# Decoder step on one core: the sample stage with 128-row stationary operands and eight moving columns

## Chip, core and metric

The program runs on one core of one Trainium2 chip. The metric is the device time of one execution in microseconds, as the median over runs. Before the change it is 1843.23 us over 3 runs (1843.18 to 1850.88). TensorE's clock has two levels, 1.2 and 2.4 GHz; the profile gives them as a granted clock of 0.50 and 1.00.

## The reference, cut to what matters

One step of a hybrid causal decoder for a prompt of 1024 tokens and 8 samples of one new token each. Each sample has 512 cached keys in 4 pages of 128. The change concerns the attention of the samples (group A, 8 heads of 64):

```
k_idx_all = concat([cache_idx_k[page_table], k_idx])           # 512 + 1 keys of 64
s  = einsum('bthd,bsd->bths', q_idx, k_idx_all) * 64 ** -0.5
sc = einsum('bths,bth->bts', relu(s), w_idx * 8 ** -0.5)        # 8 index heads -> one score per key
_, idx = top_k(sc, 128)
kg, vg = the chosen keys and values (cached pages, or the new token's own)
logits = einsum('bthd,btkhd->bthk', q, kg) * 64 ** -0.5 + bias(q_pos - key_pos)
att    = einsum('bthk,btkhd->bthd', softmax(logits), vg)
```

The kernel doesn't gather: it takes logits for all 513 keys, adds -1e30 where a key isn't among the chosen, and goes on with all of them. After the samples come the 1024 prompt tokens with the same kind of sparse attention, the output projection, a cross-attention and a convolutional FFN.

## The kernel before, in words

All five engines have programs written out by hand, with semaphores between them; what stands in an engine's program is its order. A float32 product on TensorE is recorded as two pairs of a weight load (LDWEIGHTS) and a MATMUL. A transpose through `tr` (line 2020) is one pair.

The work runs in this order: normalisation and the combined input projection (25 slots of 128 columns); during it VectorE and ScalarE search, bit by bit, for the prompt's top-k thresholds, and VectorE then turns the scores into masks and raises `masked` (line 1617). Then comes the sample stage on TensorE (lines 2198 to 2274), then the prompt's attention in 64 items (8 blocks of queries by 8 heads, from line 2277), then the rest.

The sample stage of before, in TensorE's order:

- Index scores (L2203 to L2225). For each sample four turns of its index keys (`s_idx_pages`, 128 keys by 64), one product with the 8 index queries stationary and 512 keys moving (L2219), and one that weighs the 8 heads and adds them into a row per sample (`combine`, L2203). ScalarE copies the turned keys (L1108) and applies the relu (L1114) between.
- Keys (L2228 to L2243). For each of 32 pages four turns of `s_k_page`, and four products of `s_q_heads` (128 by 64 stationary, zero but for one sample's 8 columns) with the turned page (128 keys moving), L2241. All samples add into one tile of 64 rows by 512 keys. ScalarE copies each turned page (L1119).
- The new tokens' own logits (L2247), the mask and the position bias (L2255, L2256), the softmax on VectorE and ScalarE (L1513 to L1523, L1121 to L1124), turns of the probabilities.
- Values (L2263, L2267). 32 products with 64 columns of probabilities stationary and 512 value columns moving, all added into one tile of 64 by 512; a copy, four turns, and 8 small copies that pick each head's own 64 columns into `s_att` (L1531).

SyncE issues all loads of this stage from one queue, one at a time: per page a read of the page number (L665) and the DMA (L692 for keys, L685 for values). Four buffers of keys and four of values go round. Its last loads here wait for `s_att`: the position bias tile `bt` and the prompt's values `v` (2 MB), which were written to memory earlier.

VectorE has a depthwise convolution of 31 taps to do for the prompt beside this: 124 steps of 512 columns (L1632, L1635), which `TAPS_SAMPLE` (32, 24, 20) lays around the sample stage's VectorE work and `TAPS_IN` (a number for each block) into the attention's items. GpSimd does 62 steps of the same convolution (`tap_step`), 36 of them behind `masked` and before it waits for `bt`; from `bt` it makes `nb`, which the attention's blocks 2 to 7 read.

Of the kernel before, what the change touches and what calls it, by code (L numbers as in the profile page):

```python
# [24 lines left out]
P = 128  # L25
# [194 lines left out]
TAPS_SAMPLE, TAPS_IN = (32, 24, 20), (0, 0, 1, 1, 1, 1, 1, 1)  # L220
# [29 lines left out]
N_ITEMS, N_LATE, N_PAGES, N_SV = len(ITEMS), sum(1 for b, _ in ITEMS if b >= 4), DB * NPG, DB + 1  # L250


def build(nc, a, o):
# [187 lines left out]
    wsel = rc.take("wsel", [NH, DB, DB])  # L441
    rself = rc.take("s_relu_self", [NH, DB])
    r = rh.again()
# [6 lines left out]
    rsm = [r.take(f"s_relu{i}", [NH, KEYS]) for i in range(2)]  # L450
    assert kis_at + 8 * S <= r.at - rh.start
# [5 lines left out]
    qbd = r.take("s_q_heads", [P, CT, DB * 64])  # L457
    spT = r.take("s_probsT", [P, DB * (NPG * 64 + NH)])
# [10 lines left out]
    vpg += [rw.again(4096).take("s_v_pages2", [P, NPG, DA]), rh.again(kis_at).take("s_v_pages3", [P, NPG, DA])]  # L469
# [86 lines left out]
    kip_in = [sem(f"kip_in{i}") for i in range(4)]  # L556
# [4 lines left out]
    si_t, si_c, si_s, si_r, si_w = (sem("si_" + x) for x in "tcsrw")  # L561
# [70 lines left out]
    def _(sp):  # L632
# [48 lines left out]
        def v_pages(b):  # L681
            if b == 2:
                sp.wait_ge(w_lo, SLOT_O + 1)
            for q in range(NPG):
                sp.dma_start(vpg[b % 4][:, q, :], A["cache_v"][0, bass.ds(page(NPG * b + q), 1)].rearrange("a p h d -> p (a h d)")).then_inc(v4_in[b % 4], 16)  # L685

        for r in range(2):
            sp.wait_ge(kv_out[r], 64)
        for i in range(DB * NPG):
# [18 lines left out]
        sp.dma_start(v_[:, :, :], o["v_prompt"][0, 0].rearrange("(t p) h d -> p t (h d)", p=P)).then_inc(v_in, 16)  # L708
# [46 lines left out]
    def _(pool):  # L755
# [3 lines left out]
        pool.memset(wsel[:, :, :], 0.0).then_inc(wsel_ok, 1)  # L759
# [39 lines left out]
        pool.memset(qbd[:, :, :], 0.0)  # L799
        pool.memset(spT[:, :], 0.0).then_inc(qbd_z, 1)  # L800
# [67 lines left out]
    def _(act):  # L868
# [171 lines left out]
        for kind, i in order_of_w_in():  # L1040
            if kind == "gemm":
                pass
            elif kind == "evict":
# [4 lines left out]
                if i == 3 * 4 + 2:  # L1048
                    act.wait_ge(in_c, 15)
                    act.wait_ge(wsel_ok, 1)  # L1050
                    flat = wsel[:, :, :].rearrange("h b c -> h (b c)")
                    act.activation(flat[:, 0:64:9], kw[64:72, S:T], ACT.Copy, scale=R8).then_inc(wsel_ok, 1)
# [42 lines left out]
        act.activation(rself[:, :], ps[0:NH, 4, 0:DB], ACT.Relu, scale=DH ** -0.5).then_inc(si_r, 1)  # L1095
        for b in range(DB + 1):
            if b == 4:
                act.wait_ge(in_c, 3 * NIN)
                act.wait_ge(qbd_z, 1)
                for m in range(CT):  # L1100
                    for e in range(2):
                        ins = act.activation(qbd[64 * e:64 * e + 64, m, 2 * m + e:DB * 64:64 + NH], qx[64 * e:64 * e + 64, m, S:T], ACT.Copy)
                ins.then_inc(qbd_ok, 1)
            if b < DB:
                act.wait_ge(si_t, b + 1)
                if b >= 2:
                    act.wait_ge(si_s, b)
                act.activation(kis[b % 2][:, :], ps[0:DH, b % 2, :], ACT.Copy).then_inc(si_c, 1)  # L1108
            if b >= 1:
                n = b - 1  # L1110
                act.wait_ge(si_s, n + 2)
                if n >= 2:
                    act.wait_ge(si_w, n - 1)
                act.activation(rsm[n % 2][:, 0:PAST], ps[0:NH, 2 + n % 2, :], ACT.Relu, scale=DH ** -0.5).then_inc(si_r, 1)  # L1114
        for n in range(DB * NPG):
# [3 lines left out]
            act.activation(kpt[n % 2][:, :, :], ps[:, n % 2, :].rearrange("p (m n) -> p m n", m=CT), ACT.Copy).then_inc(sk_c, 1)  # L1119
        act.wait_ge(sb_t, 1)  # L1120
# [5 lines left out]
        act.wait_ge(qbd_z, 1)  # L1126
        for q in range(NPG):
            act.activation(spT[:, :].rearrange("p (b x) -> p b x", b=DB)[:, :, q * 64:q * 64 + NH],
                           ps[:, 0, q * 64:(q + 1) * 64].rearrange("p (b h) -> p b h", b=DB), ACT.Copy)
        act.activation(pdT[:, :], ps[0:8, 1, 0:64], ACT.Copy).then_inc(sp_c, 1)  # L1130
        act.wait_ge(sv_t, DB)
        act.activation(adds[:, 0:DA], ps[0:64, 2, :], ACT.Copy).then_inc(sl_c, 1)
# [277 lines left out]
    def _(dve):  # L1410
# [273 lines left out]
        dve.wait_ge(in_c, 3 * (NIN - 1))  # L1684
        dve.wait_ge(aux_c, AUX_CONV)
        dve.wait_ge(conv_out, 48)
        taps(TAPS_SAMPLE[0])
# [328 lines left out]
    def _(pe):  # L2016
# [184 lines left out]
        def combine(n):  # L2201
            pe.wait_ge(si_r, n + 2)
            pe.matmul(ps[0:DB, 6, :], wsel[:, n, :], rsm[n % 2][:, 0:PAST], start=(n == 0), stop=(n == DB - 1)).then_inc(si_w, 1)  # L2203

        pe.wait_ge(si_c, 1)
        for b in range(DB):
            mm = pe.matmul(ps[0:NH, 4, b:b + 1], qis[:, b, :], kws[0:DH, b:b + 1], start=True, stop=True)
        mm.then_inc(si_s, 1)
        for b in range(DB):
            pe.wait_ge(kip_in[b // 2], 16 * 2 * NPG)  # L2210
            if b >= 2:
                pe.wait_ge(si_c, b)
            for q in range(NPG):
                mm = tr(ps[0:DH, b % 2, q * P:(q + 1) * P], kip[:, NPG * b + q, :])
            mm.then_inc(si_t, 1)
            pe.wait_ge(si_c, b + 2)
            if b >= 2:
                pe.wait_ge(si_r, b)
            pe.matmul(ps[0:NH, 2 + b % 2, :], qis[:, b, :], kis[b % 2][:, :], start=True, stop=True).then_inc(si_s, 1)  # L2219
            if b == 1:  # L2220
                pe.wait_ge(si_r, 1)
                for n in range(DB):
                    pe.matmul(ps[0:DB, 7, 0:1], wsel[:, n, :], rself[:, n:n + 1], start=(n == 0), stop=(n == DB - 1))
            if b >= 1:
# [494 lines left out]
```

## Time and profile before

| | us |
|---|---|
| median of 3 runs | 1843.23 |
| profiled execution, device time | 1848.77 |
| its span (first to last instruction) | 1847.0 |
| TensorE busy in the span | 1678.3 (91%) |
| VectorE busy | 1106.0 (60%) |
| GpSimd busy | 787.1 (43%) |
| ScalarE busy | 656.4 (36%) |

The profile's chain of work that ended last, followed back from the last instruction, is TensorE for 81% of the span, "issue" (an engine that waits for nothing that the profile shows) and VectorE for 5% each. A busy time is the union of an engine's instructions in the records; matmuls overlap there, so that a TensorE that is shown busy throughout may still be loading weights for most of the time. "PEld" is the weight load, shown apart.

### The profile page before, as it was taken

To read this page: it belongs to the slowest core of one execution; us is meant where nothing else is said; L and a number is where in the kernel's file an instruction comes from. 1 tells how busy PE (TensorE), PEld (TensorE's weight loads), DVE (VectorE), ACT (ScalarE), POOL (GpSimd) and SP (SyncE) were. 2 spreads that over 40 slices of the span, in tenths; PEclk is the share of its full clock that TensorE was granted. 3 is DMA by queue.
4 is the path that set the end of the run, shared out by engine and by line. 5 is a ranking of instruction groups with operands and counts; after the bars stand their busy time and mean duration, and the time that the engine had idled before them with its cause. 6 is when DMAs were issued, how large, how long until landed. Compare 5 with 4: busy or idle time off the path is not lost.

```text
span 1847.0 us, 27778 instructions
## 1 busy us (share of the span) xinstructions
PE 1678.3 (91%) x10191; PEld 1532.3 (83%) x10191; DVE 1106.0 (60%) x1818; ACT 656.4 (36%) x1436; POOL 787.1 (43%) x439
## 2 busy tenths in 40 slices
PE   5479999999898799968999789999999999999998
PEld 3379889997372578758898689999999999999998
DVE  0463689999964477655764774455455455455466
ACT  4334568582221565341333343132032032122123
POOL 0412124423997388528631124344344334434431
PEclk9689999999697799979997889999999999999999
DMA  7301122222253200224431011111111111111112
GB/s 256 103 18 41 46 58 67 58 76 78 66 163 91 69 1 1 66 84 114 126 110 40 2 45 58 47 48 45 48 54 37 57 47 41 52 46 47 47 39 97
DMA packets 150722, 119.61 MB, mean 65 GB/s; under 512 B 11108, under 2 KB 132188, under 8 KB 150322
## 3 DMA queue, kind: packets, MB, share of 16 engines
q1 hardware_dynamic: 140437, 111.15, 19.7%
q10 hardware_dynamic: 10157, 6.67, 1.2%
q8 instruction: 90, 1.47, 0.3%
q14 instruction: 38, 0.31, 0.1%
HBM read 102.46 MB, written 16.00 MB: 64 GB/s over the span
## 4 chain that ended last, share of the span: by engine, by line
PE 81%; issue 5%; DVE 5%; ACT 4%; POOL 2%; DMA 2%; SPq 1%; ACTq 0%; DVEq 0%; POOLq 0%
PE ps L2028 57%; PE ps L2020 5%; PE ps L2321 3%; PE ps L2303 3%; PE ps L2267 2%; POOL w_lo L772 1%; PE ps L2609 1%; PE ps L2241 1%; PE ps L2045 1%; PE ps L2128 1%; PE ps L2203 1%; PE ps L2219 1%; PE ps L2129 1%; POOL w_hi L770 1%; PE ps L2457 1%
## 5 line engine op out<-in xcount | busy, mean ns | idle before, releaser
L2028 PE MATMUL ps<-h_hi,w_hi 128*128 128x344 f32 (+3 forms) x1784 | 581.3, 326 | 25.6 <-POOL w_lo L772 10.6
L2028 PE MATMUL ps<-h_lo,w_hi 128*128 128x344 f32 (+3 forms) x1784 | 575.5, 323 | 0.0
L2028 PE MATMUL ps<-h_hi,w_lo 128*128 128x344 f32 (+3 forms) x1784 | 575.2, 322 | 0.0
L770 POOL TENSOR_SCALAR w_hi<-w_raw 128x1024 fp32r<-128x1024 f32 (+1 forms) x125 | 141.0, 1128 | 872.9 <-PE ps L2028 693.3
L2028 PEld LDWEIGHTS ps<-h_hi,w_hi 128*128 128x128 f32 (+1 forms) x1784 | 338.4, 190 | 33.8 <-DVE xT L1752 12.6
L2028 PEld LDWEIGHTS ps<-h_lo,w_hi 128*128 128x128 f32 (+1 forms) x1784 | 338.5, 190 | 2.6
L2028 PEld LDWEIGHTS ps<-h_hi,w_lo 128*128 128x128 f32 (+1 forms) x1784 | 338.6, 190 | 0.4
L772 POOL TENSOR_TENSOR w_lo<-w_raw,w_hi 128x1024 fp32r<-128x1024 f32 (+1 forms) x125 | 334.2, 2674 | 10.4
L1955 DVE TENSOR_TENSOR xT<-xT,ps 128x344 f32<-128x344 f32 x240 | 123.0, 513 | 152.7 <-PE ps L2028 152.1
L1936 DVE SCALAR_TENSOR_TENSOR up_conv<-up,fw,up_conv 128x1024 f32<-128x1024 f32 x44 | 61.2, 1391 | 205.7 <-ACT upl L1380 205.7
L2028 PE MATMUL ps<-g_hi,w_hi 128*128 128x344 f32 (+2 forms) x528 | 169.7, 321 | 3.2 <-DVE xT L1955 3.2
L2028 PE MATMUL ps<-g_lo,w_hi 128*128 128x344 f32 (+2 forms) x528 | 169.8, 322 | 0.0
L2028 PE MATMUL ps<-g_hi,w_lo 128*128 128x344 f32 (+2 forms) x528 | 169.7, 321 | 0.0
L816 POOL TENSOR_TENSOR conv_sum_p<-conv_sum_p,conv_product_p 128x1024 f32<-128x1024 f32 x58 | 136.9, 2360 | 4.8
L1389 ACT ACTIVATE g_hi<-up_conv 128x1032 fp32r<-128x1032 f32 x22 | 23.5, 1066 | 321.5 <-DVE up_conv L1946 316.2
L1377 ACT ACTIVATE up<-ps 128x344 f32<-128x344 f32 (+1 forms) x132 | 61.7, 468 | 203.0 <-PE ps L2028 104.8
L2028 PEld LDWEIGHTS ps<-g_hi,w_hi 128*128 128x128 f32 x528 | 99.9, 189 | 3.5 <-DVE xT L1955 3.5
L1577 DVE TENSOR_SCALAR_CACHE_REDUCE hits<-sc,th_cand,th_less 128x768 uint8<-128x768 f32 (+1 forms) x124 | 100.9, 870 | 1.1
L2028 PEld LDWEIGHTS ps<-g_hi,w_lo 128*128 128x128 f32 x528 | 99.9, 189 | 0.0
L2028 PEld LDWEIGHTS ps<-g_lo,w_hi 128*128 128x128 f32 x528 | 99.7, 189 | 0.0
L1635 DVE SCALAR_TENSOR_TENSOR ps<-u,cw,ps 128x512 f32<-128x512 f32 x116 | 87.4, 754 | 2.5
L1378 ACT ACTIVATE up_conv<-ps,fw 128x344 f32<-128x344 f32 (+1 forms) x132 | 85.9, 651 | 0.0
(365 smaller groups left out, 2731.9 us busy)
## 6 DMA issues: line engine op xcount, KB each, us to landing
w_raw<-in_w_up SPq DMA_DIRECT2D x44, 512.0 KB, 3.7
w_raw<-in_w_in SPq DMA_DIRECT2D x24, 512.0 KB, 3.6
w_raw<-in_w_o SPq DMA_DIRECT2D x24, 512.0 KB, 4.0
w_raw<-in_w_down SPq DMA_DIRECT2D x22, 512.0 KB, 3.7
s_k_page<-in_cache_k SPq DMA_DIRECT2D x32, 256.0 KB, 2.8
s_v_pages<-in_cache_v SPq DMA_DIRECT2D x32, 256.0 KB, 2.9
x_spill<-xT SPq DMA_DIRECT2D x1, 4128.0 KB, 12.5
x_tok<-in_x_prompt SPq DMA_DIRECT2D x2, 2048.0 KB
```

What stands on the lines that cost most here:

```text
L770: pool.tensor_scalar(view(wh), view(wr), 1.0, 0.0, ALU.mult, ALU.add).then_inc(w_hi, 1)
L772: pool.tensor_tensor(view(wl), view(wr), view(wh).bitcast(F32), ALU.subtract).then_inc(w_lo, 1)
L816: self_.link(pool.tensor_tensor(yp[:, 0:w], yp[:, 0:w], yx[:, 0:w], ALU.add))
L1377: act.activation(e[:, 2 + t0:2 + t1], src, ACT.Copy)
L1378: ins = act.activation(y_[:, cols], src, ACT.Identity, scale=fw[:, 2, bass.ds(tile, 1)], bias=fw[:, 3, bass.ds(tile, 1)])
L1577: dve.tensor_scalar(hit(b), srow(b), col(cand, b), col(less, b), ALU.is_ge, ALU.add, accum_out=col(cnt, b)).then_inc(th_cnt, 1)
L1635: dve.scalar_tensor_tensor(out=acc if j else y[:, m, t0:t0 + 512], in0=u[:, m, j + t0:j + t0 + 512], scalar=cw[:, CT * j + m:CT * j + m + ...
L1936: dve.scalar_tensor_tensor(out=y_[:, 0:S], in0=e[:, 1:1 + S], scalar=w(1), in1=y_[:, 0:S], op0=ALU.mult, op1=ALU.add)
L1955: dve.tensor_tensor(xT[:, m, cols], xT[:, m, cols], ps[:, DOWN_BANKS[n % 5], 0:CH], ALU.add).then_inc(res_c, 1)
L2020: return pe.transpose(out, in_, ident[q:q + n, q:q + n])
L2028: mm = pe.matmul(out, view(w)[:, k, m0:m0 + m], x(k), start=(k == 0 and q == 0), stop=(k == ktiles - 1 and q == 2))
L2303: mm = pe.matmul(ps[:, 6 + b % 2, h * DH:(h + 1) * DH], pt[n % 2][:, k, :], v_[:, k, h * DH:(h + 1) * DH], start=(k == 0), stop=(k == b))
```

## The change

What it does, by parts:

- Index scores. The turned keys of a page (64 by 128 keys) are now stationary and the 8 index queries of the sample move: 32 products instead of 8, with 128 keys in the rows of the output and 8 columns each. The relu is one instruction over all 256 columns; the weights of the heads are spread over 128 rows by one product with ones; VectorE multiplies and adds over the heads (`sample_scores`), and TensorE turns the four tiles back (`index_scores`, between the fourth and fifth key page).
- Keys. The turned page is stationary (128 by 128) and the 8 columns of the sample's `s_q_heads` move; the logits come with keys in the rows and are turned back at the end (one copy and five turns more). The new tokens' own logits go ahead of the page loop, with one stationary column and eight moving.
- Values. 128 by 128 tiles of a value page are stationary, the 8 columns of probabilities move: for each sample four column tiles by (one self product and four pages). The result is already laid out by heads; the copy and the four turns after it go.
- VectorE. The scores and the top-k come right behind the masks, then the sample's taps, 4 taps, the softmax, 24 taps; 96 taps instead of 48 go into the attention's items.
- Loads. No wait for the key and value write-backs ahead of the key pages; `v` goes into the key loop behind page 11; six buffers of values instead of four, so that six samples' values are asked for in the key loop; `bt` waits for the turned probabilities instead of `s_att`.
- GpSimd no longer clears two large tiles ahead of its taps.

```diff
-TAPS_SAMPLE, TAPS_IN = (32, 24, 20), (0, 0, 1, 1, 1, 1, 1, 1)
+TAPS_SAMPLE, TAPS_IN = (4, 24), (1, 1, 1, 1, 2, 2, 2, 2)
...
@@ SyncE: loads
-        for r in range(2):
-            sp.wait_ge(kv_out[r], 64)
         for i in range(DB * NPG):
             if i >= 4:
                 sp.wait_ge(sk_t, i - 3)
             sp.dma_start(kpg[i % 4][:, :], ...).then_inc(k_in[i % 4], 16)
             if i == 3 * NPG - 1:
+                for r in range(2):
+                    sp.wait_ge(kv_out[r], 64)
                 sp.wait_ge(si_t, DB)
+                sp.wait_ge(masked, 1)
+                sp.dma_start(v_[:, :, :], o["v_prompt"]...).then_inc(v_in, 16)
             if i == 4 * NPG - 1:
-                sp.wait_ge(si_w, DB)
-            if i % NPG == NPG - 1 and i // NPG < 4:
+                sp.wait_ge(si_w, 1)
+            if i % NPG == NPG - 1 and i // NPG < 6:
                 v_pages(i // NPG)
-        for b in range(4, DB):
-            sp.wait_ge(sv_t, b - 3)
-            v_pages(b)
-        sp.wait_ge(s_att, 1)
+        sp.wait_ge(sp_t, 1)
         sp.dma_start(bt[:, :, :], toeplitz).then_inc(bt_in, 16)
-        for r in range(2):
-            sp.wait_ge(kv_out[r], 64)
-        sp.dma_start(v_[:, :, :], o["v_prompt"]...).then_inc(v_in, 16)
+        for b in range(6, DB):
+            sp.wait_ge(sv_t, b - 5)
+            v_pages(b)
...
@@ VectorE
+        def sample_scores():
+            dve.wait_ge(si_r, 1)
+            dve.tensor_tensor(rsw[:, :], rself[:, :], wT[:, :], ALU.mult).then_inc(si_d, 1)
+            dve.wait_ge(si_r, 2)
+            weights = ps[:, 3, 0:64].rearrange("p (b h) -> p b h", b=DB)
+            for q in range(NPG):
+                of = slice(q, DB * NPG, NPG)
+                ins = dve.tensor_tensor(sps[:, of, :], srl[:, of, :], weights, ALU.mult)
+            self_.link(ins)
+            dve.tensor_reduce(ssT[:, :, :].rearrange("p q b -> p b q"), ..., AX.X, ALU.add).then_inc(si_d, 1)
...
-        taps(TAPS_SAMPLE[0])
-        sample_taps()
-        sample_top_k()
-        taps(TAPS_SAMPLE[1])
-        sample_softmax()
-        taps(TAPS_SAMPLE[2])
+        sample_scores()
+        sample_top_k()
+        sample_taps()
+        taps(TAPS_SAMPLE[0])
+        sample_softmax()
+        taps(TAPS_SAMPLE[1])
         sample_heads()
...
@@ TensorE: index scores, keys, values
+        pe.matmul(ps[:, 3, 0:64], ones[0:NH, :], wdiag[:, :, :].rearrange("k b h -> k (b h)"), start=True, stop=True)
...
-            pe.matmul(ps[0:NH, 2 + b % 2, :], qis[:, b, :], kis[b % 2][:, :], start=True, stop=True).then_inc(si_s, 1)
+                for q in range(NPG):
+                    at = (NPG * n + q) * NH
+                    mm = pe.matmul(ps[:, 2, at:at + NH], kis[n % 2][:, q * P:(q + 1) * P], qis[:, n, :], start=True, stop=True)
...
+        def index_scores():
+            pe.wait_ge(si_d, 1)
+            pe.matmul(ps[0:DB, 7, 0:1], rsw[:, :], ones[0:NH, 0:1], start=True, stop=True)
+            pe.wait_ge(si_d, 2)
+            for q in range(NPG):
+                mm = tr(ps[0:DB, 6, q * P:(q + 1) * P], ssT[:, q, :])
+            mm.then_inc(si_w, 1)
...
                 for m in range(CT):
-                    mm = pe.matmul(ps[0:64, 4, q * P:(q + 1) * P], qbd[:, m, b * 64:(b + 1) * 64], kpt[(n - 1) % 2][:, m, :], ...)
+                    mm = pe.matmul(ps[:, 4, at:at + NH], kpt[(n - 1) % 2][:, m, :], qbd[:, m, b, :], ...)
...
-        pe.matmul(ps[0:64, 2, :], pdT[:, :], ksm[:, 1, :], start=True, stop=False)
         for b in range(DB):
-            pe.wait_ge(v4_in[b % 4], 64 * (b // 4 + 1))
-            for q in range(NPG):
-                mm = pe.matmul(ps[0:64, 2, :], spT[:, (b * NPG + q) * 64:(b * NPG + q + 1) * 64], vpg[b % 4][:, q, :], ...)
+            pe.wait_ge((v4_in + pages_in)[b], 64 if b < 4 else 16 * 2 * NPG + 64)
+            for m in range(CT):
+                out, cols = ps[:, 7, 256 + (m * DB + b) * NH:256 + (m * DB + b + 1) * NH], slice(m * P, (m + 1) * P)
+                pe.matmul(out, ksm[:, 1, cols], pdT[:, b * NH:(b + 1) * NH], start=True, stop=False)
+                for q in range(NPG):
+                    mm = pe.matmul(out, vpg[b % 6][:, q, cols], spT[:, q * 64 + b * NH:q * 64 + (b + 1) * NH], start=False, stop=(q == NPG - 1))
             mm.then_inc(sv_t, 1)
-        for m in range(CT):
-            mm = tr(ps[:, 7, 256 + m * 64:256 + (m + 1) * 64], adds[:, m * P:(m + 1) * P])
```

## Rows read from the trace of the kernel before

**Rows 1.** By stages: span, busy time (instructions) of each engine, granted clock, DMA, GB/s.

```profile
450.10:489.80 39.70, 34.25 (x97) 6.34 (x97) 38.02 (x45) 10.39 (x25) 32.06 (x20) 0.59 0.17 56
489.80:550.00 60.20, 55.00 (x388) 43.51 (x388) 49.79 (x82) 19.12 (x32) 57.21 (x34) 0.93 0.59 175
550.00:565.50 15.50, 9.23 (x78) 6.33 (x76) 5.04 (x10) 3.37 (x10) 14.77 (x9) 0.58 0.00 0
565.50:598.00 32.50, 32.39 (x66) 9.54 (x66) 13.61 (x18) 0.04 (x1) 22.89 (x14) 0.88 0.44 130
598.00:600.50 2.50, 0.46 (x4) 0.33 (x4) 1.30 (x8) 2.45 (x5) 0.00 (x0) 0.98 0.00 0
600.50:612.10 11.60, 2.62 (x9) 1.74 (x9) 0.82 (x7) 2.31 (x9) 5.57 (x3) 0.50 0.82 272
```

**Rows 2.** The chain that ended last, in order: start, us, what.

```profile
455.16 0.47 PE ps L2223 x16
...
491.73 1.90 PE ps L2241 x8
493.62 1.05 PE ps L2020 x4
...
541.13 0.59 PE ps L2020 x4
541.72 1.02 PE ps L2241 x8
...
550.03 4.49 PE ps L2247 x64
...
567.50 30.44 PE ps L2267 x64
...
601.03 11.01 DMA v<-out_v_prompt
```

**Rows 3.** Instructions in time, TensorE, the later cross-attention (4 moving columns).

```profile
966.26 2.84 PE L2457 MATMUL ps<-x_sprobsT,x_v 128*128 128x4 f32 x24
973.65 6.99 PE L2457 MATMUL ps<-x_sprobsT,x_v 128*128 128x4 f32 x32
```

**Rows 4.** One line's instructions: min/median/max ns, first and last start.

```profile
L2457 PE MATMUL ps<-x_sprobsT,x_v x64: 252/354/375, 966.3 to 980.3; 128*128 128x4 f32 x64
```

**Rows 5.** Windows as in rows 1, around two stretches of few moving columns.

```profile
549.90:552.60 2.70, 2.70 (x50) 2.70 (x47) 0.00 (x0) 0.00 (x0) 2.60 (x2) 1.00 0.00 0
552.60:554.40 1.80, 1.80 (x19) 1.80 (x18) 0.00 (x0) 0.00 (x0) 1.72 (x2) 0.50 0.00 0
966.30:969.00 2.70, 2.70 (x27) 2.70 (x25) 2.60 (x5) 2.55 (x7) 0.00 (x0) 1.00 0.17 47
973.70:980.30 6.60, 6.60 (x34) 6.60 (x33) 3.87 (x8) 2.97 (x10) 0.00 (x0) 0.50 0.00 0
```

**Rows 6.** SyncE's issues in time.

```profile
450.88 3.66 SPq L692 DMA_DIRECT2D s_k_page<-in_cache_k  x4
455.30 3.60 SPq L685 DMA_DIRECT2D s_v_pages<-in_cache_v  x4
```

**Rows 7.** ScalarE and VectorE, groups by form: busy us, mean ns, idle before.

```profile
L1119 ACT ACTIVATE s_kT<-ps 128x512 f32<-128x512 f32 x32 | 19.1, 598 | 42.7 <-PE ps L2020 42.7
...
L1635 DVE SCALAR_TENSOR_TENSOR ps<-u,cw,ps 128x512 f32<-128x512 f32 x71 | 53.6, 755 | 2.5
...
L1509 DVE MAX8 s<-s_scores 8x8 f32<-8x513 f32 x16 | 10.9, 682 | 0.5
```

**Rows 8.** VectorE in time: the last mask.

```profile
460.73 0.69 DVE L1616 TENSOR_SCALAR sc<-sc 128x1024 f32<-128x1024 f32 x1
```

**Rows 9.** Windows as in rows 1: the attention's blocks 1 and 4.

```profile
619.70:631.80 12.10, 10.69 (x65) 7.72 (x65) 5.00 (x20) 8.69 (x27) 0.00 (x0) 0.95 0.01 2
...
665.70:687.70 22.00, 22.00 (x153) 17.80 (x152) 16.62 (x50) 13.67 (x27) 19.00 (x11) 1.00 0.01 1
```

**Rows 10.** GpSimd in time; in brackets its idle time before and what ended it.

```profile
606.45 2.35 POOL L838 TENSOR_TENSOR nb<-bt,sc 128x1024 f32<-128x1024 f32 x1 [16.86 <-DMA bt<-toep_d]
```

More of the change, by code:

```diff
@@ L248 @@
 ITEMS = [(b, h) for b in range(NB) for h in range(NH)]
-N_ITEMS, N_LATE, N_PAGES, N_SV = len(ITEMS), sum(1 for b, _ in ITEMS if b >= 4), DB * NPG, DB + 1
+N_ITEMS, N_LATE, N_PAGES, N_SV = len(ITEMS), sum(1 for b, _ in ITEMS if b >= 4), DB * NPG, DB
 def build(nc, a, o):
@@ L449, in build @@
     kis = [r.take(f"s_idxT{i}", [DH, PAST]) for i in range(2)]
-    rsm = [r.take(f"s_relu{i}", [NH, KEYS]) for i in range(2)]
-    assert kis_at + 8 * S <= r.at - rh.start
+    srl = r.take("s_relu", [P, DB * NPG, NH])
+    sps = r.take("s_products", [P, DB * NPG, NH])
+    ssT = r.take("s_scores_T", [P, NPG, DB])
+    r = rh.again(CT * 4 * T)
     ssc = r.take("s_scores", [DB, KEYS])
@@ L455, in build @@
     kpt = [r.take(f"s_kT{i}", [P, CT, P]) for i in range(2)]
-    qbd = r.take("s_q_heads", [P, CT, DB * 64])
-    spT = r.take("s_probsT", [P, DB * (NPG * 64 + NH)])
+    slT = r.take("s_logits_T", [P, NPG * 64])
+    slf = r.take("s_logits_self", [1, 64])
+    r = rh.again(CT * 4 * T + 2 * NH * 2 * P * 4)
+    spT = r.take("s_probsT", [P, NPG * 64])
     pd = r.take("s_self_prob", [64, 8])
@@ L554, in build @@
     block = ctx.enter_context(nc.Block())
-    kip_in = [sem(f"kip_in{i}") for i in range(4)]
+    pages_in = [sem(f"pages_in{i}") for i in range(4)]
     srb_in, srb_ok, qbd_ok = sem("srb_in"), sem("srb_ok"), sem("qbd_ok")
@@ L1094, in _ @@
         act.wait_ge(si_s, 1)
-        act.activation(rself[:, :], ps[0:NH, 4, 0:DB], ACT.Relu, scale=DH ** -0.5).then_inc(si_r, 1)
-        for b in range(DB + 1):
-            if b == 4:
+        act.wait_ge(si_t, 1)
+        act.activation(rself[:, :], ps[0:NH, 3, 64:64 + DB], ACT.Relu, scale=DH ** -0.5).then_inc(si_r, 1)
+        for b in range(DB):
+            act.wait_ge(si_t, b + 1)
+            if b >= 2:
+                act.wait_ge(si_s, b)
+            act.activation(kis[b % 2][:, :], ps[0:DH, b % 2, :], ACT.Copy).then_inc(si_c, 1)
+            if b == 3:
                 act.wait_ge(in_c, 3 * NIN)
@@ L2208, in _ @@
         mm.then_inc(si_s, 1)
-        for b in range(DB):
[L2210 to L2218, printed above, removed]
-            pe.matmul(ps[0:NH, 2 + b % 2, :], qis[:, b, :], kis[b % 2][:, :], start=True, stop=True).then_inc(si_s, 1)
[L2220 to L2224, printed above, removed]
-                combine(b - 1)
@@ L2226, in _ @@
[L2226 to L2228 removed]
+        for b in range(DB + 1):
+            if b < DB:
+                pe.wait_ge(pages_in[b // 2], 16 * 2 * NPG)
+                if b >= 2:
+                    pe.wait_ge(si_c, b)
+                for q in range(NPG):
+                    mm = tr(ps[0:DH, b % 2, q * P:(q + 1) * P], kip[:, NPG * b + q, :])
+                mm.then_inc(si_t, 1)
+            if b >= 1:
+                n = b - 1
+                pe.wait_ge(si_c, n + 2)
+                for q in range(NPG):
+                    at = (NPG * n + q) * NH
+                    mm = pe.matmul(ps[:, 2, at:at + NH], kis[n % 2][:, q * P:(q + 1) * P], qis[:, n, :], start=True, stop=True)
+                mm.then_inc(si_s, 1)
```

103 lines of the change are left out of this document (49 added, 54 removed).

## The prediction

> **What bounds the kernel now.** I read the granted clock and the stages first, then the chain of waits, then the instructions that the change resembles. The sample stage, from the end of the input projection to the first values of the prompt's attention, is 162 us of the span [rows 1]. In each of its stages TensorE ends last: it is busy for 34.3 of 39.7 us in the index scores, 55.0 of 60.2 in the key pages and 32.4 of 32.5 in the values. Only the last stretch, 11.6 us, is a wait for a load: the chain shows 11.0 us for `v` [rows 1, 2]. The reader is to see the clock beside this: 0.59 in the index scores, 0.93 in the key pages, 0.88 in the values. So TensorE's own pace sets this stage, and what the change makes of the clock counts as much as what it makes of the instructions.
>
> A key page costs 1.05 us for four turns and 1.90 for four products (eight pairs) at a clock of 0.50, and 0.59 + 1.02 at 1.00 [rows 2]: 2.95 and 1.61 us. Both include the short gaps where TensorE hands a page to ScalarE, whose copy of 598 ns fits beside it [rows 7].
>
> **What a pair costs with 128 stationary columns and few moving.** This kernel has that shape already, in the cross-attention: 128 by 128 stationary, 4 columns moving. 24 pairs take 2.84 us at a clock of 1.00 and 32 take 6.99 at 0.50 [rows 3, 5]. Less one instruction's own 0.25 and 0.35 us [rows 4] that is (2.84 - 0.25)/23 = 0.113 us and (6.99 - 0.35)/31 = 0.214 us a pair. A pair of the key loop now takes 1.02/8 = 0.128 and 1.90/8 = 0.238 [rows 2]. So eight moving columns in place of 128 save next to nothing, because the weight load takes the pair's place. And the values get 320 such pairs (8 samples by 4 column tiles by 5 products, two pairs each) for the 64 of before.
>
> The Trainium skill ("TensorE: Matmul & The Clock Gate", section "LDWEIGHTS (loading the stationary operand)") gives a load P/1.2 ns for P columns, so 107 ns for 128, whatever the clock. At 1.00 the trace agrees (0.113); at 0.50 it shows 0.214, and the measurement decides. By the page the 320 pairs would cost 34 us, by the row 68.
>
> **What the clock does.** In the same cross-attention the clock was 1.00 until 969.0 and 0.50 in the next such stretch, with TensorE and its loads busy throughout both [rows 5]. The same shows behind the key loop: the self logits, with one moving column, start at 1.00 and are at 0.50 after 2.7 us, again without a gap [rows 5]. Ahead of both falls the engine did pairs with one and with four moving columns. The key loop of before runs at 0.93 in the mean, with pairs of 128 moving columns [rows 1, 2]; the change makes these eight and leaves four turns a page as they are. So the new loop stands nearer to the two stretches that fell. I take the index stage to fall to 0.50 some 4 us in (the mean of 0.59 puts the fall of before about 7 us in, [rows 1]), and the key loop and the values to stay at 0.50.
>
> **The sum, against the profiled execution (1848.8 us).**
>
> 1. Index scores. Now 39.7 us [rows 1]. New: 0.9 us of small products, then eight samples, each with four turns and eight pairs, as one key page: two at 1.61, six at 2.95. 0.9 + 3.2 + 17.7 = 21.8, so -17.9.
> 2. New tokens' logits. 4.5 us behind the loop [rows 2] go. The 64 pairs ahead of it load one column: between 0.47/16 = 0.03 us (8 by 8, [rows 2]) and 0.214 a pair, 1.9 to 13.7; I take 1.9, the nearest row being the one with the small load. The turn back of the scores, five pairs more at 1.05/4 each, is 1.3. Together -1.3.
> 3. Key pages. 32 by 2.95 = 94.4 for 60.2 [rows 1, 2]: +34.2. The lower bound is twelve loads a page at 0.214 with every gap closed, 2.57 us or -12.2; the upper one is a late page, below.
> 4. Behind the loop: two copies (at most 0.6 us [rows 7], and 0.2) and five turns (1.3): +2.1. Mask, bias and softmax stay as they are.
> 5. Values. 320 by 0.214 = 68.5 for 32.5 [rows 1]: +36.0. At 1.00 they would be 36.2, so even then no gain.
> 6. Copy and turns behind the values. 2.5 us [rows 1], of which 8 small copies of about 0.17 stay: -1.1.
> 7. The wait for `bt` and `v`. It goes; what stays is the way from the first scores to the first product with `v`, two items of 12.1/8 = 1.5 us [rows 9]: 3 for 11.6, so -8.6.
> 8. 48 more taps of 0.755 us [rows 7] in the attention. In block 1 VectorE is idle for 7.1 of 12.1 us, in block 4 for 5.4 of 22.0 [rows 9], and each gets eight taps, 6.0 us. Free in total, 36 if all of it is on the path; I take +3, for block 4 and for the taps that stand before an item's own work in blocks 0 and 1.
>
> The sum is +46.4, so 1895.2. The profiled execution stands 5.5 us above the median of the runs; beside that it is 1890.
>
> **What I cost at nothing.** The top-k: 16 maxima of 0.68 us [rows 7] and as many replacements, some 25 us on VectorE, start when page 4 is reached and end long before the loop does. The masks end at 461.4 [rows 8], before the new index scores; behind the waiting `sample_scores` stand only the sample's own work and the taps, and GpSimd needs `masked` alone. The new step ahead of the bit search (64 columns) delays `masked` by less than half a us, which GpSimd's slack takes up: it has its 36 taps done at 589.6 and waits 16.9 us for `bt` [rows 10]; in the forecast `bt` lands at about 590 and the attention starts at about 652. The cleared tiles don't matter for the same reason, since GpSimd waits for `masked` behind them. SyncE: four pages take 4.4 us to issue [rows 6], so a group of four keys and four values takes 8.8, under the 11.8 that TensorE takes for four pages at 0.50; the 2 MB of `v` sit behind page 11 and take some 11 us of transfer [rows 2], in which page 12 could come a few us late: 0 to +8, taken as 0. `bt`, and behind it the values of samples 6 and 7, wait for the turned probabilities; they are due 50 us later, after six samples of 8.6 us.
>
> **The rivals.**
>
> *The clock holds (faster).* If turns alone keep the clock at 1.00 from the index stage on, everything turns. Place: the key loop; it decides as soon as a page passes at 1.6 us. Index scores 0.9 + 8 by 1.61 = 13.8 (-25.9); key pages then wait for SyncE, 4 by 1.61, 20 by 2.2 (a key and a value issue each, [rows 6]), 8 by 1.61, 63.3 (+3.1); item 4 falls to +1.5, values +3.7 and the rest as above: -25.6, so 1823, or 1818 beside the median. For it: the key loop of before ran at 0.93 with the same turns [rows 1]. Against it: both stretches of rows 5. 5%.
>
> *The clock holds until the key loop's end and falls in the values.* They have no turns between their pairs. At 0.214 a pair they add 32.3 to the case above: 1850 beside the median, no change. Against it the index scores of before, at 0.59 with turns between [rows 1]. 6%.
>
> *Loads don't slow with the clock.* [...] An index sample or page at 0.50 is then 1.05 + 8 by 0.113 + 0.35 of gaps = 2.3: index 17.9 (-21.8), pages 73.6 (+13.4), values +3.7: -10.6, 1833 beside the median. Rows 3 speak against it directly. 3%.
>
> *The taps come onto the path.* All 48, +33 on the forecast: 1922. Speaks for it block 4, where VectorE has no more idle time than it gets; against it that blocks 5 to 7 are longer still. 4%.
>
> **How the numbers follow.** The forecast has 81%: 1890, from 1870 (shorter gaps in the loop, the fall of the clock three us later, no tap on the path) to 1908 (late pages, more taps on the path). With the other cases outside, a range of 1866 to 1908 holds the time 8 times in 10. Within 0.5% (9 us; what runs of this kernel can tell) means 1834 to 1852. Faster: the clock holds, loads that don't slow, and 1% for the unnamed, 9%. The same: the second rival, 6%. Slower: the rest, 85%.
>
> **What would show it.** In the profile of the changed kernel: the pairs of the value products 0.21 us apart and some 68 us in all; a clock of 0.50 from a few us into the index scores to the first blocks of the attention; key pages 2.6 to 3 us apart; no wait for `bt` or `v` ahead of the attention; GpSimd's `nb` no longer waiting for `bt`. A clock of 1.00 in the key loop, or value pairs at 0.11 us, would make the prediction wrong; VectorE ending last in block 4 by more than a few us would make it too low.

## The result and the profile after

The changed kernel takes 1891.55 us in the median of 4 runs (1886.61 to 1892.19), the kernel before 1843.2 beside it (4 runs, 1840.48 to 1850.88): a ratio of 1.025 with a 95% interval of 1.0214 to 1.0285. It is slower, by about what the sum said. The profiled execution took 1891.11 us with a span of 1888.9, against 1847.0 before: 41.9 us to be found.

The same stages as in [rows 1], now with the new tokens' logits (469.2 to 470.9) as one of their own: span, then busy time (instructions) of TensorE, its weight loads, VectorE, ScalarE and GpSimd, granted clock, DMA share, GB/s.

```profile
450.40:469.20 18.80, 18.18 (x116) 15.62 (x117) 10.62 (x12) 6.66 (x19) 9.02 (x7) 0.70 0.42 118
469.20:470.90 1.70, 1.70 (x66) 1.66 (x65) 1.04 (x5) 0.64 (x2) 1.60 (x2) 0.50 0.00 0
470.90:553.70 82.80, 80.07 (x391) 79.35 (x390) 31.58 (x63) 19.11 (x32) 78.80 (x45) 0.50 0.55 178
553.70:566.10 12.40, 5.91 (x18) 2.55 (x18) 4.74 (x9) 3.72 (x10) 11.77 (x8) 0.50 0.01 2
566.10:640.70 74.60, 74.52 (x320) 72.88 (x320) 16.70 (x24) 2.38 (x4) 34.63 (x20) 0.50 0.14 43
640.70:642.10 1.40, 0.00 (x0) 0.00 (x0) 1.30 (x8) 0.00 (x0) 0.00 (x0) 0.50 0.00 0
642.10:645.50 3.40, 2.44 (x9) 1.86 (x10) 2.42 (x9) 1.15 (x5) 0.00 (x0) 0.50 0.00 0
...
645.40:830.60 185.20, 175.31 (x1081) 134.60 (x1080) 148.33 (x373) 94.93 (x208) 110.60 (x60) 0.93 0.10 32
```

The last row is the prompt's attention, from its first product with `v` to the sums of the layer norm behind it; before, that stretch was this:

```profile
612.10:787.30 175.20, 167.93 (x1081) 130.65 (x1081) 117.04 (x327) 94.86 (x205) 116.51 (x64) 0.97 0.07 23
```

Beside the predicted terms, in us of the profiled executions:

| stage | before | after | measured | predicted |
|---|---|---|---|---|
| index scores | 39.7 | 18.8 | -20.9 | -17.9 |
| new tokens' logits and the stretch behind the loop | 15.5 | 1.7 + 12.4 | -1.4 | -1.3 + 2.1 |
| key pages | 60.2 | 82.8 | +22.6 | +34.2 |
| values | 32.5 | 74.6 | +42.1 | +36.0 |
| behind the values | 2.5 | 1.4 | -1.1 | -1.1 |
| wait for `bt` and `v` | 11.6 | 3.4 | -8.2 | -8.6 |
| attention (taps) | 175.2 | 185.2 | +10.0 | +3 |
| all else | 1509.8 | 1508.7 | -1.1 | 0 |
| span | 1847.0 | 1888.9 | +41.9 | +46.4 |

The reader is to see three things in the rows. The clock: 0.70 in the index scores, then 0.50 in every stage to the attention, where before the key pages ran at 0.93 and the values at 0.88 [rows 1]. TensorE is busy for 74.52 of the values' 74.60 us, and its weight loads for 72.88 of them. And 320 instructions stand where 66 stood.

How the clock fell, in two windows (the values of a line in the order given above), with TensorE busy without a gap on both sides:

```profile
454.00:458.00 4.00, 4.00 (x33) 3.37 (x32) 3.93 (x5) 2.35 (x8) 0.00 (x0) 1.00 0.82 233
458.00:462.00 4.00, 4.00 (x20) 3.50 (x20) 3.23 (x4) 1.62 (x5) 0.60 (x1) 0.50 0.80 232
```

33 instructions in 4 us at 1.00, 20 at 0.50: what is mostly weight loads slows nearly with the clock. The instructions in time (start, us, line, operands, count, in brackets the idle time before and what ended it) show the new tokens' logits, one key page that came late, and the first two groups of values:

```profile
469.16 1.75 PE L2248 MATMUL ps<-s_q_heads,kT 128*1 128x8 f32 x64
...
502.75 1.11 PE L2035 MATMUL ps<-ident,s_k_page 128*128 128x128 f32 x4 [2.72 <-DMA s_k_page<-in_cache_k]
503.66 1.71 PE L2264 MATMUL ps<-s_q_heads,s_kT 128*128 128x8 f32 x8
505.22 1.09 PE L2035 MATMUL ps<-ident,s_k_page 128*128 128x128 f32 x4
506.11 1.71 PE L2264 MATMUL ps<-s_q_heads,s_kT 128*128 128x8 f32 x8
...
566.13 0.59 PE L2289 MATMUL ps<-s_self_probT,ksm 8*128 8x8 f32 x2 [0.57 <-ACT s_self_probT L1134]
566.65 1.88 PE L2291 MATMUL ps<-s_probsT,s_v_pages 128*128 128x8 f32 x8
568.46 0.59 PE L2289 MATMUL ps<-s_self_probT,ksm 8*128 8x8 f32 x2
568.98 1.88 PE L2291 MATMUL ps<-s_probsT,s_v_pages 128*128 128x8 f32 x8
```

A key page takes 506.11 - 503.66 = 2.45 us, not 2.95: 1.56 for the eight pairs of its products and 0.89 for the four of its turns. One page waits 2.72 us for its load. A group of ten value pairs takes 568.46 - 566.13 = 2.33 us, so 0.233 a pair.

GpSimd no longer waits for `bt`. The instruction that waited 16.86 us [rows 10] now follows its predecessor at once:

```profile
588.02 2.34 POOL L824 TENSOR_TENSOR conv_sum_p<-conv_sum_p,conv_product_p 128x1024 f32<-128x1024 f32 x1
590.44 2.34 POOL L846 TENSOR_TENSOR nb<-bt,sc 128x1024 f32<-128x1024 f32 x1
```

### The profile page after: what moved, and what is told of

Same layout as the page of the kernel before. It is cut to its first block, busy times and chain, and to the rows that moved or that the text cites. A ratio compares the mean times of both kernels' runs of the same rounds, so it can differ in the third digit from the quotient of the medians.

```text
span 1888.9 us, 28320 instructions
## 1 busy us (share of the span) xinstructions
PE 1730.1 (92%) x10470; PEld 1638.0 (87%) x10470; DVE 1101.2 (58%) x1824; ACT 652.3 (35%) x1428; POOL 783.1 (41%) x437
## 4 chain that ended last, share of the span: by engine, by line
PE 54%; issue 5%; DVE 3%; POOL 2%; ACT 1%; DMA 1%; DVEq 0%; POOLq 0%; ACTq 0%
PE ps L2043 42%; PE ps L2035 3%; PE ps L2340 3%; PE ps L2322 3%; PE ps L2628 1%; POOL w_lo L782 1%; PE ps L2476 1%; DMA w_raw<-in_w_o 1%; POOL w_hi L780 0%; DVE c_h L1799 0%; PE ps L2359 0%; PE ps L2442 0%; PE ps L2375 0%; PE ps L2420 0%; PE ps L2467 0%
```

## The experiments

My theory: a pair of 128 stationary and 8 moving columns costs its weight load, a load slows with the clock, and such pairs, one behind the other, keep the clock at 0.50 where the products of before brought it back. The rivals: the clock in a stage comes from the stage ahead of it; the key loop is slow by its loads; the attention is longer because it starts at 0.50. The first four kernels ran on one chip beside the kernel before (1846.13 us, 13 runs).

### The values of before put back

```diff
+pe.matmul(ps[0:64, 2, :], pdT[:, :], ksm[:, 1, :], start=True, stop=False)
 for b in range(DB):
-    for m in range(CT):
-        pe.matmul(out, ksm[:, 1, cols], pdT[:, b * NH:(b + 1) * NH], start=True, stop=False)
-        for q in range(NPG):
-            mm = pe.matmul(out, vpg[b % 6][:, q, cols], spT[:, q * 64 + b * NH:q * 64 + (b + 1) * NH], ...)
+    for q in range(NPG):
+        mm = pe.matmul(ps[0:64, 2, :], spT[:, (b * NPG + q) * 64:(b * NPG + q + 1) * 64], vpg[b % 5][:, q, :], ...)
...
```

> The changed kernel with the value products of before put back (64 padded probability columns stationary, 512 value columns moving, the result copied and turned), five buffers for values. Theory A, the products with eight moving columns cost what a weight load costs at a clock of 0.50, and 512 moving columns bring the clock back to 1.00: the value stage takes 32 to 35 us for 74.6, the clock rises within some 8 us of its start, copy and turns behind it cost 1.1 us more; 1891.5 - 42 + 1.5 = 1851 us (1846 to 1856). Rival B, the clock is low because of what came before it (the key loop) and stays at 0.50 through this stage too: 33 products at twice 0.98 us, 65 us, so about 1883.

Measured: 1846.51 us (10 runs, 1840.98 to 1851.98), a ratio to the kernel before of 1.0005 (0.9987 to 1.0023). Windows of the key pages, the values and the attention:

```profile
472.40:555.20 82.80, 80.06 (x391) 79.35 (x390) 32.60 (x63) 19.10 (x32) 78.70 (x46) 0.50 0.53 165
...
568.70:601.00 32.30, 32.30 (x66) 9.62 (x66) 16.55 (x22) 0.00 (x0) 30.86 (x18) 0.88 0.45 130
...
607.00:788.00 181.00, 171.07 (x1081) 130.58 (x1081) 148.23 (x373) 94.91 (x208) 110.45 (x60) 0.96 0.07 23
```

The values take 32.3 us at 0.88, although the key loop ahead of them ran at 0.50 throughout. The clock is the stage's own: the rival is out, it asked for 65 us. The time is 5 us under the expectation. In the profile the attention is 4.2 us shorter than in the changed kernel as well, and the stretch behind it, whose code no edit touches, 6.5 (293.7 for 300.2); both differ between executions of one kernel too (below).

### The keys of before put back

```diff
-    mm = pe.matmul(ps[:, 4, at:at + NH], kpt[(n - 1) % 2][:, m, :], qbd[:, m, b, :], ...)
+    mm = pe.matmul(ps[0:64, 4, q * P:(q + 1) * P], qbd[:, m, b * 64:(b + 1) * 64], kpt[(n - 1) % 2][:, m, :], ...)
...
```

> The changed kernel with the key products of before put back (padded queries stationary, 128 keys moving, self logits behind the loop), five buffers for values. Theory A, 128 moving columns beside the turns bring the clock back to 1.00 within the loop: the loop takes 62 to 66 us for 82.8 (SyncE's issues then set its pace), the tail 15.5 for 12.4; the values stay at 0.50 and 74.6 us; 1891.5 - 19 + 3 = 1875 (1868 to 1881). Rival B, the slower loop comes from its loads (v and value pages issued between key pages) and not from the products: the loop stays at 80 us or more and the time at 1890 to 1895.

Measured: 1878.07 us (4 runs), ratio 1.017 (1.0139 to 1.02). The key pages and the values:

```profile
471.20:537.10 65.90, 57.21 (x395) 45.45 (x394) 31.54 (x68) 19.79 (x34) 62.81 (x35) 0.90 0.67 208
...
553.40:627.90 74.50, 74.49 (x320) 72.90 (x320) 16.68 (x23) 2.36 (x4) 49.70 (x28) 0.50 0.19 57
```

The loop is back at 0.90 with the loads of the changed kernel in it, but for one sample's values, so the loads aren't what made it 82.8 us. Behind the loop the clock falls, at 539.2, as it does in the kernel before (552.6 [rows 5]). There the values brought it back; the changed values don't, and take 74.5 us: again the stage's own products decide.

### Both put back, the rest as changed

> The changed kernel with key and value products of before put back; index scores, the order of the loads and the taps stay as changed; four buffers for values. Theory A, index scores -21 us and the wait for bt and v -8 are real gains that the two products hid: 1843.2 - 21 + 3 (key loop at SyncE's pace) - 8 + 4 to 10 (taps in the attention) = 1821 to 1827. Rival B, the gain of the index stage only moves the wait to the key pages, which load no earlier: 1835 to 1843.

Measured: 1824.48 us (4 runs), ratio 0.989 (0.986 to 0.9921), faster than either kernel. Windows of index scores, key pages, values, the wait ahead of the attention, and the attention; below them what TensorE waited for in the key pages (us in total, times, longest):

```profile
451.60:470.00 18.40, 17.93 (x115) 15.38 (x115) 11.90 (x11) 6.48 (x18) 11.77 (x9) 0.71 0.43 121
470.00:534.20 64.20, 56.88 (x396) 45.31 (x395) 32.05 (x68) 19.75 (x34) 61.12 (x34) 0.90 0.62 197
...
549.10:580.60 31.50, 31.49 (x66) 9.43 (x66) 16.56 (x22) 0.00 (x0) 29.94 (x18) 0.91 0.56 167
...
583.20:586.10 2.90, 1.55 (x9) 1.17 (x10) 2.24 (x9) 1.62 (x6) 2.80 (x2) 0.92 0.00 0
586.10:767.10 181.00, 170.98 (x1081) 130.46 (x1081) 148.32 (x373) 94.88 (x208) 128.31 (x70) 0.96 0.08 25
```

```profile
PE ps L2036 <- DMA s_k_page<-in_cache_k: 7.3, 2, 5.0
```

The index scores keep their gain (18.4 for 39.7) and the wait keeps its own (2.9 for 11.6). Of the 30 us that these give, 4.0 go in the key loop, which waits 7.3 us for two pages (5.2 for three in the kernel before), and 5.8 in the attention.

### The taps of before put back

```diff
-TAPS_SAMPLE, TAPS_IN = (4, 24), (1, 1, 1, 1, 2, 2, 2, 2)
+TAPS_SAMPLE, TAPS_IN = (4, 72), (0, 0, 1, 1, 1, 1, 1, 1)
```

> The changed kernel with the distribution of taps of before (76 taps beside the sample stage, six fewer a block in the attention). Theory A, the attention's +10 us are VectorE's additional taps, half of it by a fall of the clock that they bring about in block 6: 1891.5 - 10 = 1881 (1879 to 1884), with 72 taps (54 us) hidden beside the 75 us of values. Rival B, the attention is longer because it starts at a clock of 0.50 after the values: no change, 1890 to 1893.

Measured: 1878.58 us (4 runs), ratio 1.0177 (1.0143 to 1.021) for the changed kernel's 1.025, which is 13 us. The attention, and below it how the attention of the kernel before began:

```profile
648.00:823.00 175.00, 167.33 (x1082) 129.98 (x1081) 117.10 (x327) 95.58 (x208) 110.61 (x60) 0.98 0.07 23
```

```profile
612.10:620.90 8.80, 8.80 (x34) 7.34 (x35) 1.93 (x12) 4.14 (x18) 6.02 (x4) 0.50 0.00 1
```

It is 175.0 us, as before. Its clock is 0.50 at its start, until 655.4, but so is that of the kernel before, until 620.9. So the start isn't what differs, and rival B is out; what a start at 0.50 costs no run shows. The +10.0 come in two parts. Where the clock held until the last 4 us of the attention, 48 more taps make 181.0 (the kernels with the values and with both put back), +5.8. Between the two kernels with both products put back (one with the taps of before, below), counted from the last product with `v` of a block to that of the next, 2.3 of it lie in block 4 and 2.9 in blocks 5 to 7. In the changed kernel the clock falls at 816.4 already, in this gap, in which TensorE waits for VectorE's copy of the turned probabilities:

```profile
814.79 0.27 PE L2035 MATMUL ps<-ident,logits 128*128 128x128 f32 x1
816.77 1.08 PE L2035 MATMUL ps<-ident,logits 128*128 128x128 f32 x4 [1.71 <-DVE probsT L1716]
```

The rest of the attention then runs at half the clock: 185.2, another 4.2. I had the gap down as the cause. But the same gap stands in the kernel with both products put back, and there the clock stays at 1.00 for more than 5 us behind it, until 763.1:

```profile
757.38 0.63 PE L2036 MATMUL ps<-ident,logits 128*128 128x128 f32 x4 [1.71 <-DVE probsT L1717]
```

```profile
757.40:763.00 5.60, 4.73 (x40) 4.40 (x40) 0.80 (x2) 0.60 (x1) 3.39 (x2) 1.00 1.09 343
```

So the gap alone doesn't explain the early fall. The kernel with the loads put back (below) took 181.0 us for its attention in one profile, with the fall at 826.3, and 183.4 in another, with the fall at 822.9: one program, two times. Why the clock falls earlier in one execution than in another stays open.

### A higher clock beside the same value pairs

24 single-pass products of 512 columns, which nothing reads, stand ahead of the values, and 4 in each group, between the new token's product and the pages'. This kernel, the next two and the first under "What the experiments point to" ran on one chip, beside 1849.65 us for the kernel before.

```diff
+pe.wait_ge(w_lo, SLOT_O + 1)
+for _ in range(24):
+    pe.matmul(ps[:, 4, :], wh[1][:, 0:P], wh[1][:, 0:512], start=True, stop=True)
 pe.wait_ge(sp_c, 1)
...
     pe.matmul(out, ksm[:, 1, cols], pdT[:, b * NH:(b + 1) * NH], start=True, stop=False)
+    for _ in range(4):
+        pe.matmul(ps[:, 4, :], wh[1][:, 0:P], wh[1][:, 0:512], start=True, stop=True)
...
```

> The changed kernel with work added that nothing reads: 24 products of 512 columns (single pass, w_hi on both sides) ahead of the values, 4 such products ahead of each of the 32 groups of value pairs. The value pairs themselves are unchanged. Theory A, their 0.21 us is the clock's doing: the added columns bring the clock to 1.00 and hold it, the pairs stand 0.11 us apart, a group's ten pairs take 1.1 to 1.25 us for 2.33; with 4 by 0.23 us added a group the stage is some 65 to 70 us behind a start of some 10 us, so the time is 1885 to 1900. Rival B, a pair of 128 stationary and 8 moving columns takes 0.21 us here whatever the clock, or the clock stays low because of the pairs: pairs 0.21 apart, and the time 1891 + 10 + 30 to 55 = 1930 to 1955.

Measured: 1963.93 us, one run. The clock rose to 1.00 at 569.1 and fell again at 579.3, in the fourth group, although TensorE was busy throughout. So the added columns didn't hold it, and both ranges that I had given for the time were too low. But the same instruction now stands at both clocks, three us apart; L2294 are the added products, L2296 the page pairs:

```profile
577.73 0.95 PE L2296 MATMUL ps<-s_probsT,s_v_pages 128*128 128x8 f32 x8
578.61 0.38 PE L2292 MATMUL ps<-s_self_probT,ksm 8*128 8x8 f32 x2
578.92 1.78 PE L2294 MATMUL ps<-w_hi 128*128 128x512 f32 x4
580.50 1.71 PE L2296 MATMUL ps<-s_probsT,s_v_pages 128*128 128x8 f32 x8
```

One line's shortest, median and longest ns, between 572 and 579 us and then between 582 and 690:

```profile
L2296 PE MATMUL ps<-s_probsT,s_v_pages x24: 171/256/256, 573.2 to 578.4; 128*128 128x8 f32 x24
...
L2296 PE MATMUL ps<-s_probsT,s_v_pages x213: 215/361/362, 581.9 to 689.9; 128*128 128x8 f32 x107
```

The first of the eight is the short one. Less that, seven pairs take 0.95 - 0.17 = 0.78 us at 1.00, 0.111 each, and 1.71 - 0.215 = 1.495 at 0.50, 0.214 each. The pair's cost is the clock's doing. What would hold the clock under these pairs stays open.

### The new tokens' values ahead of the pages

```diff
+for m in range(CT):
+    pe.matmul(ps[:, 7, 256 + m * DB * NH:256 + (m + 1) * DB * NH], ksm[:, 1, m * P:(m + 1) * P], pdT[:, :], ...)
 for b in range(DB):
     for m in range(CT):
-        pe.matmul(out, ksm[:, 1, cols], pdT[:, b * NH:(b + 1) * NH], start=True, stop=False)
...
```

> The changed kernel with the new tokens' part of the values done ahead of the pages, as four products of 64 columns in place of 32 of eight. Theory A, a pair costs 0.213 us, and a change between an 8-row and a 128-row stationary operand costs more (0.29 beside each change): the 256 page pairs stand 0.213 apart throughout, 54.5 us, and with the four products the stage is 57 us for 74.5, so 1874. Rival B, the average of 0.233 us a pair holds for page pairs too: 264 by 0.233 = 61.5, so 1878.5.

Measured: 1870.97 us (4 runs), ratio 1.0126 (1.0102 to 1.0149). The values:

```profile
565.50:622.20 56.70, 56.68 (x264) 56.47 (x264) 16.67 (x23) 2.36 (x4) 34.62 (x20) 0.50 0.19 56
```

56.7 us for the expected 57, not 61.5: without the 32 small products between them the page pairs stand 0.213 apart (256 of them are 54.5 us). The stage is 17.9 us shorter, of which the 56 pairs fewer explain 11.9 at 0.213; the other 6.0 go with the change from an 8-row stationary operand to a 128-row one and back, 32 times. The rows of the changed kernel show it at its place: there two pairs with 8 rows take 568.98 - 568.46 = 0.52 us and eight with 128 take 568.46 - 566.65 = 1.81, each some 0.1 above two and eight times 0.213.

### The loads of `bt` and `v` put back

```diff
...
-    sp.dma_start(v_[:, :, :], ...).then_inc(v_in, 16)       # behind key page 11
...
-sp.wait_ge(sp_t, 1)
-sp.dma_start(bt[:, :, :], toeplitz).then_inc(bt_in, 16)
 for b in range(6, DB):
     sp.wait_ge(sv_t, b - 5)
     v_pages(b)
+sp.wait_ge(s_att, 1)
+sp.dma_start(bt[:, :, :], toeplitz).then_inc(bt_in, 16)
+sp.dma_start(v_[:, :, :], ...).then_inc(v_in, 16)
```

> The changed kernel with the loads of bt and v where they were before, behind the sample's attention. Theory A, their new place takes 8 us out of the stretch ahead of the first prompt item's values, and costs the key loop nothing: the stretch is 11 to 12 us again for 3.3, all else stays, 1891.5 + 8 = 1899. Rival B, v in the middle of the key pages costs the loop what it saves later: the key loop shortens by several us and the time stays at 1889 to 1894.

Measured: 1891.07 us (4 runs), ratio 1.0229 (1.021 to 1.0249): no slower than the changed kernel. Windows of the key pages, the wait, the attention, and the stretch from there to the FFN, whose code no edit touches:

```profile
470.00:550.00 80.00, 79.96 (x394) 79.32 (x390) 31.75 (x63) 19.11 (x33) 76.10 (x44) 0.50 0.55 158
...
637.80:649.20 11.40, 2.62 (x9) 1.74 (x9) 2.78 (x9) 1.81 (x8) 5.68 (x3) 0.50 0.82 277
649.20:830.20 181.00, 170.99 (x1081) 130.68 (x1081) 147.82 (x372) 94.24 (x205) 116.35 (x64) 0.96 0.08 23
...
830.20:1123.50 293.30, 251.00 (x1503) 231.45 (x1504) 192.29 (x271) 104.10 (x230) 109.75 (x63) 0.92 0.25 75
```

In the changed kernel that last stretch was this:

```profile
830.60:1130.80 300.20, 256.83 (x1503) 237.26 (x1504) 195.18 (x271) 104.24 (x230) 110.17 (x63) 0.90 0.23 67
```

The wait is 11.4 us again (+8.0), the late page goes (-2.8). But the attention is 4.2 shorter and the unchanged stretch behind it 6.9, at 0.92 for 0.90: where the clock falls there differs from execution to execution. So both kernels ran once more, on one chip.

> The changed kernel itself, beside the run with the loads put back, on one chip. Theory A (the loads' new place is worth 8.1 us of waiting less 2.9 us of a late key page, as the stages of the first run showed): 5 us less than the run with the loads put back. Rival B (the time shows no gain from it): the two within 2 us.

> The changed kernel with the loads of bt and v where they were before, once more. Theory A: the stretch ahead of the first prompt values 11.4 us for 3.3, the late key page of 2.9 us gone, 5 us more than the changed kernel beside it. Rival B: the stages move as said, but the time is within 2 us of it, because what follows (falls of the clock in the attention's tail and the cross-attention) moves as much from run to run.

Measured: 1890.18 us (6 runs) for the changed kernel, 1890.22 (5 runs) with the loads put back. The stages moved as before (key pages 82.4 against 79.9 us, wait 3.3 against 11.7); the attention took 185.3 against 183.4 and the unchanged stretch 296.9 against 293.9. The time shows no gain from the loads' new place, as rival B had it. That the later falls of the clock take it back each time I can't show from two profiles each.

### What the experiments point to

The kernel with both products put back, and 34 taps behind the top-k, 42 beside the values:

```diff
-TAPS_SAMPLE, TAPS_IN = (4, 24), (1, 1, 1, 1, 2, 2, 2, 2)
+TAPS_SAMPLE, TAPS_IN = (34, 42), (0, 0, 1, 1, 1, 1, 1, 1)
```

> The kernel with both products of before put back (index scores and the order of the loads as changed), and with the taps of before too: 34 behind the top-k, where VectorE is idle for 24 us until the key loop ends, 42 beside the values (31.7 us), 6 fewer a block in the attention. Theory A, the taps in the attention are all that its 181.0 us for 175.2 come from: 1824.5 - 6 = 1818.5 (1816 to 1821). Rival B, 42 taps in 31.5 us of values put sample_heads late, and what the attention gives comes back there: 1822 to 1826.

Measured: 1824.78 us (4 runs), ratio 0.987 (0.9852 to 0.9888) against 0.989 with the taps as changed. Here rival B's time came, though not for its reason: from the last value to the first product with `v` TensorE took 5.5 us in both. The attention is 175.3 us again, and the stretch behind it 298.5 for 293.2: a gain of 6 in the stage, of which the time, with overlapping intervals, shows no more than a part. In its key pages TensorE waited 8.9 us for two pages, 6.7 for one of them. Then `v` behind the last key page:

```diff
...
-    sp.dma_start(v_[:, :, :], ...).then_inc(v_in, 16)       # behind key page 11
...
+sp.dma_start(v_[:, :, :], ...).then_inc(v_in, 16)
 sp.wait_ge(sp_t, 1)
```

> The kernel with both products and the taps of before put back, and v loaded behind the last key page instead of behind page 11 (bt stays ahead of the values). In the run without this edit TensorE waited 8.9 us for two key pages in a loop of 65.3, 6.7 of it for one. Theory A, that one wait is v's 2 MB in the queue: the loop takes 58 to 61 us, v lands during the softmax, and the stretch ahead of the first prompt values stays at 2.8 us; some 5 us less, a ratio to the kernel before of 0.984 for 0.987. Rival B, the loop runs at the pace of SyncE's issues all the same: 63 to 65 us and the same time.

Measured: 1813.93 us (5 runs, 1811.9 to 1825.26), beside 1845.16 for the kernel before, ratio 0.9838 (0.981 to 0.9867), the lowest here; its interval overlaps that of the version without this edit. The profiled execution was the slowest of the five. The key pages, and what TensorE waited for in the sample stage's loads:

```profile
469.00:530.00 61.00, 56.25 (x396) 44.78 (x395) 51.05 (x92) 19.76 (x34) 58.09 (x33) 0.92 0.66 201
```

```profile
PE ps L2036 <- DMA s_k_page<-in_cache_k: 4.8, 3, 2.1
```

The loop takes 61.0 us for 65.3, with three waits of at most 2.1 us in place of two, one of them 6.7, and the first prompt values come no later (a wait of 3.3 us).

## Why the prediction was right, point by point

**The bound.** That TensorE's pace sets the sample stage, and that the clock counts as much as the instructions, holds in the runs: the key and value stages with eight moving columns are at 0.50 (but for 10 us beside the added products), those with 128 or 512 at 0.88 to 0.93. In the key loops at 0.90 and above it also waits 5 to 9 us for pages.

**The pair.** 0.113 and 0.214 us, from four moving columns in the cross-attention [rows 3, 5], are 0.111 and 0.214 for eight in the values, in one kernel at both clocks. By the Trainium skill ("TensorE: Matmul & The Clock Gate", section "LDWEIGHTS (loading the stationary operand)") a load of 128 columns takes 107 ns; the formula names no clock, and that it holds at either was the prediction's reading. The measurement agrees at 1.00 and not at 0.50, as [rows 3] had it, and the rival in which loads don't slow is out.

**The clock.** It fell at 458.0, 7.6 us into the index scores, much as in the kernel before (457.0) and not the 4 us that I took, and stayed at 0.50 to 656.0. Both rivals in which it holds are out. The same page (section "Part 1: The HAM clock gate") ties the clock to how busy TensorE has been; in these runs it fell and stayed low with TensorE busy for 4.00 of 4.00 and 74.52 of 74.60 us, so here a full busy time in the profile doesn't tell the clock's level. What tells it stays open.

**Term 3, key pages, was the largest miss** (+22.6 for +34.2), and the step that was wrong in it is the pause. I took 2.95 us a page from the loop of before [rows 2], with the pause where TensorE hands a page to ScalarE. That loop at 0.50:

```profile
491.66 1.97 PE L2241 MATMUL ps<-s_kT,s_q_heads 128*64 128x128 f32 x8
493.56 1.12 PE L2020 MATMUL ps<-ident,s_k_page 128*128 128x128 f32 x4
494.60 1.09 PE L2241 MATMUL ps<-s_kT,s_q_heads 128*64 128x128 f32 x8
```

Eight pairs take 1.90 us and four take 1.04, each 0.19 above as many times 0.213. The changed loop still hands every page to ScalarE, but its eight and four take 1.56 and 0.89, without those pauses. What differs beside the eight columns is the stationary operand: 64 columns in the products and 128 in the turns before, 128 in both now. That the pause goes with this change of shape, as in the values, fits these rows; no run here changed the shape alone. So the page is 2.45 us, even under the lower bound of 2.57 that I gave, and 32 of them are 78.4. The rest of the 82.8 is the late page (2.7), the turns back of the index scores, which I had counted in term 2 (about 1), and the start.

**Term 5, values** (+42.1 for +36.0). 320 pairs by 0.214 left out that every fifth product has 8 rows. 0.233 a pair against 0.213 with those products moved ahead: 6 us, the whole miss.

**Term 8, taps** (+10.0 for +3). They were on the path for 5.8, about twice what I took: block 4 gave 2.3, as meant, but blocks 5 to 7, which I counted as free because they are longer, gave 2.9. An early fall of the clock made 4.2 more.

**Terms 1, 2, 4, 6, 7.** The index scores gained 3.0 more than said: the clock fell 7.6 us in and not 4, so that four samples and not two ran at 1.00, 2.7 us by my own prices. 64 pairs with one loaded column took 1.75 us for the 1.9 taken; copy and turns behind the values and the wait for `v` came within 0.4 us. `v` behind page 11 delayed one page by 2.7 us, within the 0 to 8 that I named and took as 0. The misses cancel: -11.6 and +13.1 in the three large ones, -5.2 in terms 1, 2 and 4 (1 of it by counting the scores' turns with the key pages).

**The median.** 1890 said, 1891.55 measured, by a sum 4.5 us too large and an offset between profile and median that was 5.5 in the execution of before and none in that of after (1891.11). So that the median came within 2 us is luck, twice over; what the prediction had right is the cost of a pair, the clock and the two stages that lose.

## What to carry to other kernels

Before turning a product round so that fewer columns move, count the weight loads, not the columns: 128 by 128 stationary with 8 columns moving costs the load, 0.111 us at full clock, and here it also cost the clock, which doubles that and all that stands beside it. The index scores went only from 97 pairs to 116, with eight columns moving where 512 did, and gained; the values went from 66 to 320; the keys have as many as before (388 and 391) and lost by the clock. Judge a bundle of edits by its stages: this one held 20 us of gain in the index scores under 65 us of loss in two other stages, and the version with the losing parts and the taps put back and `v` moved once more is 1.6% faster than the kernel before. A round of an old loop holds pauses that belong to its own instructions: count pairs and pauses apart before taking the round's price over to a new one.

## What I had not expected of the hardware

Between a product with an 8-row stationary operand and one with 128 rows a pair costs more than its load: ten pairs with two such changes take 2.33 us at 0.50, ten of one kind 2.13. The key loop of before shows 0.19 us at each change between 64 and 128 columns as well. Added single-pass products of 512 columns, 4 for every 10 of the small pairs, didn't hold the clock: it fell 10 us after it had risen, with TensorE busy throughout. And the stretch between the attention and the FFN, the same code in every kernel here, took 293 to 303 us, at a mean clock of 0.89 to 0.92: differences of a few us between two profiles of one program lie within that.
